# Two weight splits and the forget setup moved behind the sixth key item, and the own query's item moved forward

**Trace summary.** How to read it: one execution, slowest core, us unless ns; L and a number is a source line. 1 busy time by engine, 2 the same in 40 slices (tenths; PEclk the granted TensorE clock), 3 DMA queues, 4 the chain that set the end, 5 groups by cost and what they waited for, 6 DMA issues and landing times.

```text
span 629.7 us, 9929 instructions; the slowest of 8 cores (620.0 to 629.7 us)
## 1 busy us (share of the span) xinstructions
PE 584.9 (93%) x4172; PEld 520.9 (83%) x4172; DVE 238.8 (38%) x483; ACT 170.8 (27%) x330; POOL 115.0 (18%) x101
## 2 busy tenths in 40 slices
PE   3897997999899988986799999999999999999997
PEld 2676786876678866763599999999999999999997
DVE  3677665525347589384701211110014221111000
ACT  4766615238422422223512000000034020000000
POOL 1003543006740482462400000000000000000000
PEclk9998997999999998998989999999999999999999
DMA  8684231334333124319727899999878879888640
GB/s 241 206 268 145 99 87 50 104 99 154 102 104 115 61 90 120 115 32 267 253 75 227 270 303 315 323 369 342 299 258 270 260 262 301 287 295 296 212 139 18
DMA packets 39659, 123.32 MB, mean 196 GB/s; under 512 B 7840, under 2 KB 9000, under 8 KB 39614
## 3 DMA queue, kind: packets, MB, share of 16 engines
q1 hardware_dynamic: 37042, 116.77, 57.4%
q0 software_dynamic: 1536, 4.23, 2.5%
q10 hardware_dynamic: 1036, 1.68, 0.8%
HBM read 121.04 MB, written 1.63 MB: 195 GB/s over the span
## 4 chain that ended last, share of the span: by engine, by line
PE 74%; DVE 10%; ACT 7%; DMA 4%; issue 3%; SPq 1%; POOL 1%; ACTq 0%; DVEq 0%; POOLq 0%
PE ps L1269 47%; PE ps L373 6%; PE ps L374 6%; PE ps L377 6%; DMA raw<-in_w_in 3%; ACT Xh L703 2%; DVE Xl L477 2%; PE ps L865 2%; PE ps L885 2%; PE ps L853 2%; DVE zss L529 1%; DVE acc L495 1%; ACT Wh L298 1%; DMA kB<-in_state_b_k 1%; ACT PT L980 1%
## 5 line engine op out<-in xcount | busy, mean ns | idle before, releaser
L1269 PE MATMUL ps<-XS,slot 128*128 128x129 f32 x1792 | 202.0, 275 | 0.0
L1269 PEld LDWEIGHTS ps<-XS,slot 128*128 128x128 f32 x1792 | 201.0, 192 | 0.0
L373 PE MATMUL ps<-Wh,Xh 128*128 128x512 f32 x272 | 113.6, 418 | 16.4 <-ACT Wh L298 9.8
L377 PE MATMUL ps<-Wl,Xh 128*128 128x512 f32 x272 | 109.2, 402 | 3.3 <-POOL Wl L305 3.0
L374 PE MATMUL ps<-Wh,Xl 128*128 128x512 f32 x272 | 108.8, 400 | 0.0
L1269 PE MATMUL ps<-HS,slot 128*128 128x129 f32 x704 | 79.1, 275 | 0.0
L1269 PEld LDWEIGHTS ps<-HS,slot 128*128 128x128 f32 x704 | 78.9, 192 | 0.0
L373 PEld LDWEIGHTS ps<-Wh,Xh 128*128 128x128 f32 x272 | 53.0, 195 | 30.8 <-issue 17.9
L305 POOL TENSOR_TENSOR Wl<-raw,Wh 128x512 fp32r<-128x512 f32 x38 | 50.2, 1350 | 104.8 <-ACT Wh L298 104.8
L377 PEld LDWEIGHTS ps<-Wl,Xh 128*128 128x128 f32 x272 | 52.5, 193 | 17.3 <-POOL Wl L305 4.3
L374 PEld LDWEIGHTS ps<-Wh,Xl 128*128 128x128 f32 x272 | 52.9, 194 | 11.3 <-issue 1.2
(11 more groups left out here) (211 smaller groups left out, 518.9 us busy)
## 6 DMA issues: line engine op xcount, KB each, us to landing
slot<-in_w_layers SPq DMA_DIRECT2D x164, 512.0 KB, 5.8
raw<-in_w_in SPq DMA_DIRECT2D x24, 512.0 KB, 4.9
xt_raw<-in_x_keys_t SPq DMA_DIRECT2D x8, 512.0 KB, 5.5
x_rows<-in_x_keys SPq DMA_DIRECT2D x8, 512.0 KB, 6.0
bias<-c_dram SPq DMA_DIRECT2D x8, 512.0 KB, 4.4
xT<-in_x_own_t SPq DMA_DIRECT2D x1, 516.0 KB, 7.7
out_k_prompt<-zt ACTq DMA_DIRECT2D x2, 256.0 KB, 3.4
out_v_prompt<-V ACTq DMA_DIRECT2D x2, 256.0 KB, 3.2
```

Source lines behind the costliest of these rows:

```text
L373: nc.tensor.matmul(out, xh, h, start=k == 0, stop=False)
L377: last = nc.tensor.matmul(out, xh, l, start=False, stop=k == KT - 1)
L1269: last = nc.tensor.matmul(ps[:, bank + f, 0:TOK], slot[m % SLOTS][:, col:col + P], x[:, kt, :], start=kt == 0, stop=kt == g["last_kt"])
```

**Starting point.**

- median of 3 runs: 629.44 us (629.36 to 629.56)
- profiled execution: 631.52 us, span of its slowest core 629.7 us
- busy share of the span: TensorE 93%, VectorE 38%, ScalarE 27%, GpSimd 18%
- stretch 40 to 64 us: TensorE busy 19.72 of 24.00 us, granted clock 0.93
- stretch 64 to 78 us: TensorE busy 13.59 of 14.00 us, clock 1.00
- stretch 89 to 99.5 us: TensorE busy 7.29 of 10.50 us, clock 0.95
- stretch 99.5 to 106 us: TensorE busy 6.47 of 6.50 us, clock 0.55
- stretch 106 to 138 us: TensorE busy 32.00 of 32.00 us, clock 1.00
- forget setup on VectorE: 55.48 to 58.59 us

**Task.**

```python
def even_project(h, pos, w_in, b_f, g_qa, g_ka, g_qb, g_kb):
    z = h @ w_in
    qa = rms_norm(heads(z[..., 0:D_A], HEADS_A), g_qa)
    ka = rms_norm(heads(z[..., D_A:2 * D_A], HEADS_A), g_ka)
    va = heads(z[..., 2 * D_A:3 * D_A], HEADS_A)
    logf = jax.nn.log_sigmoid(z[..., 3 * D_A:ob] + b_f)          # the forget gates, 8 columns
    ...                                                          # qb, kb, vb in the same way, with partial rope
# even_prompt: attention A with the cumulative sum of logf as a bias, branch B dilated, one output projection
# layer 1: gated chunk mixing; after each mixer x += swiglu(rms_norm(x))
```

**Change tried.** On ScalarE the high halves of units 4 and 5 and the copy of the forget weights move from the key loop's steps 3 to 5 to the end of step 6. On VectorE the rest of the forget setup moves from behind item 4 to behind item 7. The own query's item goes, on ScalarE, ahead of the high halves of units 12 and 13 and, on VectorE, ahead of the sample's products with units 8 and 9; in group 1 nothing changes.

```diff
@@ project_dve
                 item_dve(dve, st, g, t)
                 if g == 0 and t == 0:
                     sample_input(dve, st)
-                if g == 0 and t == 4:
+                if g == 0 and t == 7:
                     forget_setup(dve, st)
                 if g == 0:
                     gemv(dve, t)
@@
             item_dve(dve, st, g, K_SAMPLE)
+            item_dve(dve, st, g, Q_OWN)
             if g == 0:
                 gemv(dve, 8)
                 gemv(dve, 9)
-            item_dve(dve, st, g, Q_OWN)
@@ project_act
             for t in range(CH):
-                if g == 0 and t in (4, 5):
-                    high(act, t)
                 if t == CH - 1:
                     for n in range(4 * b + 6, 4 * b + 10):
                         high(act, n)
@@
-                if g == 0 and t == 3:
+                if g == 0 and t == 6:
+                    for n in (4, 5):
+                        high(act, n)
                     act.wait_ge(wf_in, 16)
                     act.wait_ge(pool_zero, 1)
                     act.activation(Wf[:, :, 0:HEADS], wf_raw[:, :, :], ACT.Copy).then_inc(wf_split, 1)
@@
             item_act(act, g, K_SAMPLE)
+            item_act(act, g, Q_OWN)
             if g == 0:
                 for n in range(12, 14):
                     high(act, n)
-            item_act(act, g, Q_OWN)
             item_store(act, g, K_SAMPLE)
             item_kept(act, g, CH - 2)
```

**Predicted.** TensorE was taken to wait for others where the change acts, with TensorE-bound weight layers behind passing the loss on: 8 us late products + 2 us clock - 6 us query, about 4 to 5 us slower, giving 634.2 us, range 630.8 to 638.5.

**Effect.** Slower: a run takes 1.3% more time than it did.

| | before | after |
|---|---|---|
| time, median of 4 runs each | 629.40 us (628.66 to 629.56) | 638.08 us (635.90 to 640.88) |
| ratio, 95% interval | | 1.0134 (1.0095 to 1.0173) |
| span of the slowest core, profiled run | 629.7 us (core 4) | 639.1 us (core 3) |
| mean span of the eight cores, profiled run | 623.2 us | 630.6 us |

What follows compares the result with a forecast made beforehand.

Steps and rivals of the forecast that it cites:

- the likeliest case: Whole kernel: slower, at 634.2 us; chances 0.83 slower, 0.11 faster, 0.06 within 0.2%.
- The gain in the key loop: TensorE, key loop: with splits 4 and 5 and the forget setup gone, the eighth tile starts about 3.3 us earlier than 63.14.
- Units 8 and 9 load only behind low parts 4 and 5: Four-deep raw buffers: unit 9 lands near 76.3 us, its split moving the eighth item's square from 72.69 to about 77.4.
- The setup behind the eighth item: VectorE: the forget setup, some 3 us, now behind the eighth item, finishes near 84.5 us, 4.1 us from square to end.
- the products' delay: TensorE: forget products start near 84.5 us, when the setup finishes, instead of at 76.52, 8 us late.
- The idle stretch lowers the clock, 2 us: TensorE, at the forget products: the idle stretch before them should lower the clock and cost 2 us more.
- What the query gives back, 6 us: TensorE, own query: 3.24 us of idle and about 2.7 us at the lower clock behind it go.
- the forecast sum of 4 to 5 us: Whole kernel: 8 + 2 - 6, about 4 to 5 us slower, passed on by the TensorE-bound weight layers.
- The key copy behind units 12 and 13: A key copy the query's transposes need, now behind units 12 and 13, lands about when they are due.

**Why the prediction was right in direction and range, and where its mechanism went wrong.**

The forecast was 634.2 us with a range of 630.8 to 638.5; measured were 638.08 us. The change was said to be slower and is, by more than the likeliest case; 638.08 is a median of four runs from 635.90 to 640.88 us, two of which lay above the range.

**The main cause.** The forget setup, nine short instructions of VectorE that TensorE's forget products wait for, was moved from a stretch where GpSimd is mostly idle to one behind the late eighth item, where GpSimd makes low parts without a break. It began at 79.7 us instead of 55.0, and while GpSimd's run lasted each step took about 1.2 us instead of 0.23. It ended at 85.1 us, 0 to 1.4 us behind GpSimd's run on every core, and the products started at 85.2 us instead of 76.9 (all means of the cores). Three measurements show it. With the setup back in its old place, the other moves kept, the products started at 77.9. With the eighth item made early the setup began 6.8 us sooner, took 11.1 us instead of 4.2 to 6.2, and the products gained only 1.1 us. With GpSimd then held still behind the fourth low part of that run as well, the setup took 5.3 us and the products started at 78.4.

Neither the late start nor GpSimd makes the whole loss alone. With the forget setup alone moved, and the eighth item not late, the setup began at 75.0 us, took 7.2, and the products started at 82.2. The other way round, a setup that begins at 79.7 us and takes 2.2 us, as it did without GpSimd beside it, would end at 81.9, 3.2 us earlier than measured and still some 4 us late: an estimate, as a late setup without GpSimd was not run. One more alternative was not run: in the kernel the products read only what the setup's first step makes, and the other eight steps make the sample's sum, which is read with the forget transposes; but TensorE waits for the ninth. On the slowest core the first step ended at 80.61 us and the products started at 85.58.

The Trainium skill says in "SBUF — State Buffer", section "Who interferes with whom", that a VectorE instruction with two SBUF inputs contends with a GpSimd instruction that reads SBUF, for a port pair that is an exclusive lock. The traces agree: a small step lasts about as long as one GpSimd instruction (1.2 against 1.27 us) and ends with it, while VectorE's reduction, with one SBUF input, took 0.69 us beside the run and 0.68 elsewhere.

**The gain in the key loop** was forecast at 3.3 us for the start of the eighth tile and was 3.6: TensorE started it at 59.56 us on the slowest core instead of 63.14 on that of the kernel before, and at 59.0 instead of 62.6 in the mean of the cores. Right.

**Units 8 and 9 load only behind low parts 4 and 5.** Right as a mechanism, and somewhat large: the eighth item's square was forecast at 77.4 us and came at 75.97 on the slowest core, because low part 5 was made 0.5 us earlier and the load of unit 9 took 3.5 instead of 4.2 us. Wrong was what it was held to cause: the late item was taken for what makes the products late, but made early beside GpSimd's run, it gave back 1.1 us.

**The setup behind the eighth item** was costed at about 3 us, its length in its old place, where only the last step ran beside GpSimd. This is the step that failed: GpSimd's run was left out of it. The setup took 6.2 us on five cores and 4.2 us on three, and 11 when it came earlier. On the three the wait fell on the eighth item instead: its last product, which reads two SBUF tensors as well, took 2.4 to 3.4 us there and 0.8 to 1.0 on the others. That the products' delay came out near the forecast (8 us, measured 8.3) is in part luck. On the slowest core the item was 1.4 us less late than forecast, the stretch from its square to the setup 0.7 us shorter (3.4 instead of 4.1), and the setup 3.2 us longer.

**The idle stretch lowers the clock, 2 us.** Right. On core 4 TensorE stood idle for 8.0 us up to 86.6 us and its granted clock was 0.50 (1.2 GHz) from 84 to 92 us; in the mean of the cores the thirty-two products took 9.4 instead of 7.1 us from the first start to the last: 2.3 us.

**What the query gives back, 6 us,** was read off the slowest core, the worst but one for it. There TensorE had been idle for 3.24 us in front of the own query's transposes and then ran at a clock of 0.55 for 6.5 us. Over the eight cores the idle was 0.9 to 3.5 us, 2.4 in the mean, and on four of them the clock stayed at 1.00 behind it. From the last forget product to the forget transposes the cores took 22.0 us before and 18.4 after: 3.6 us given back. This term was too large by 2.4 us. It makes most of the difference between the forecast sum of 4 to 5 us and the 6.9 us measured at the transposes.

**The key copy behind units 12 and 13** was said to land about when it is due. It did: it ended at 107.10 us, and the query's transposes began at 107.52 on that core. In this kernel TensorE came late enough to hide it. Without the setup's delay it does not: with the setup put back TensorE waited 3.2 to 4.1 us for it, and with the copy moved ahead of the two units the forget transposes came 4.8 us and the forget sums 2.2 us earlier.

How the three moves add up, at the forget transposes: the query's item alone 0.7 us, the forget setup alone 3.5 us, the two splits together with the query's item 3.7 us, all three 6.9 us. The two splits alone were not run. Of the 8.7 us between the medians 7.4 are in the mean end of the cores' layers; the rest goes with the slowest core, which in the profiled executions lay 8.5 us above the mean span after the change and 6.5 before.

**What to carry to other kernels.**

Short VectorE steps like these, most with two SBUF tensors as inputs, should not be moved beside a long run of GpSimd subtractions: here their price was the length of a GpSimd instruction each (1.2 us instead of 0.23), and the chain ended when the run did or up to 1.4 us behind it. Before a chain is moved behind another item, look at what the neighbour engine does in the new place, not only at whether VectorE is idle there; the one long step of the old place (1.14 us) was already to be seen in the trace. And a gain that is read off the slowest core should be looked up on the others, since the slowest core can be one with a long wait (here 3.24 us against 2.4 in the mean).

**What had not been expected of the hardware.**

- Steps of 8 elements a partition, 0.23 us alone, took 1.2 us each beside GpSimd's subtractions, about as long as the GpSimd instruction, which itself kept 1.25 to 1.3 us. So did the setup's second step, a tensor-scalar product with one tensor and a column of scalars (0.23 us before the change, 1.24 after).
- Other VectorE instructions kept their time beside the same run: the reduction of 512 elements 0.69 us, the reciprocal 0.20, and the product of 512 elements that reads PSUM and one SBUF tensor 0.69.
- GpSimd was held up too where VectorE came first: on the slowest core the GpSimd instruction that began at 78.83 us, during the item's last product of 512 elements, took 1.71 us.
- Idle times of TensorE around 2 us did not always lower its clock: behind 2.1 us of idle one core kept 1.00 from 97 to 108 us, while behind 3.24 us another had 0.55 in the next 6.5 us.
